# The opening of a two-layer hybrid streaming encoder: first input chunks taken by block and by quarter of the features, inverse roots copied to SBUF, half of the scaling on GpSimd

**Trace summary.** How to read it: one execution, slowest core, us unless ns; L and a number is a source line. 1 busy time by engine, 2 the same in 40 slices (tenths; PEclk the granted TensorE clock), 3 DMA queues, 4 the chain that set the end, 5 groups by cost and what they waited for, 6 DMA issues and landing times.

```text
span 1201.1 us, 17879 instructions
## 1 busy us (share of the span) xinstructions
PE 1155.9 (96%) x7230; PEld 1039.5 (87%) x7230; DVE 624.6 (52%) x1070; ACT 437.0 (36%) x768; POOL 58.3 (5%) x46
## 2 busy tenths in 40 slices
PE   4699999999999999999999999999999999999996
PEld 3589999999996677689999999999999757769996
DVE  4852332336548876663375233233554887666135
ACT  3452221222247544451165223122223845445122
POOL 1000001000000000002130000100000000000211
PEclk9899999999999999999999999999999999999998
DMA  9611120111123543274131211111103261106003
GB/s 332 246 64 46 35 63 23 36 44 58 34 82 127 171 149 115 71 281 150 47 109 43 75 35 35 51 37 36 57 10 105 86 221 44 44 12 251 1 27 132
DMA packets 71867, 107.69 MB, mean 90 GB/s; under 512 B 3952, under 2 KB 59376, under 8 KB 70512
## 3 DMA queue, kind: packets, MB, share of 16 engines
q1 hardware_dynamic: 71792, 106.67, 26.5%
HBM read 93.91 MB, written 11.70 MB: 88 GB/s over the span
## 4 chain that ended last, share of the span: by engine, by line
PE 88%; DVE 7%; ACT 3%; DMA 1%; issue 1%; SPq 0%; POOLq 0%; DVEq 0%; ACTq 0%
PE psum L898 56%; PE psum L1262 6%; PE psum L1317 5%; PE psum L1296 3%; PE psum L1331 1%; PE psum L889 1%; DVE h_lo L1800 1%; ACT rot L1462 1%; PE psum L1252 1%; DVE w_lo L1905 1%; PE psum L1313 1%; PE psum L1215 1%; PE psum L1251 1%; PE psum L1100 1%; PE psum L1272 1%; PE psum L1277 1%
## 5 line engine op out<-in xcount | busy, mean ns | idle before, releaser
L898 PE MATMUL psum<-h_hi,w_hi 128*128 128x384 f32 x1392 | 473.3, 340 | 14.3 <-DVE h_lo L1858 9.3
L898 PE MATMUL psum<-h_lo,w_hi 128*128 128x384 f32 x1392 | 466.1, 335 | 0.0
L898 PE MATMUL psum<-h_hi,w_lo 128*128 128x384 f32 x1392 | 466.0, 335 | 0.0
L898 PEld LDWEIGHTS psum<-h_hi,w_hi 128*128 128x128 f32 x1392 | 261.8, 188 | 21.0 <-DVE h_lo L1858 10.1
L898 PEld LDWEIGHTS psum<-h_hi,w_lo 128*128 128x128 f32 x1392 | 262.1, 188 | 0.5 <-issue 0.5
L898 PEld LDWEIGHTS psum<-h_lo,w_hi 128*128 128x128 f32 x1392 | 261.8, 188 | 0.0
L1905 DVE TENSOR_TENSOR w_lo<-raw,w_hi 128x1024 fp32r<-128x1024 f32 x61 | 77.3, 1268 | 202.7 <-ACT w_hi L1457 201.6
L1457 ACT ACTIVATE w_hi<-raw 128x1024 fp32r<-128x1024 f32 (+1 forms) x62 | 65.3, 1053 | 251.6 <-PE psum L898 173.8
L1317 PE MATMUL psum<-pT,ckv 128*128 128x512 f32 x144 | 74.1, 597 | 0.0
L1522 ACT ACTIVATE probs_p<-psum,nmax 128x128 f32<-128x128 f32 (+1 forms) x72 | 25.2, 362 | 120.8 <-DVE esink L1905 120.8
L1906 DVE SCALAR_TENSOR_TENSOR x<-psum,mod,x 128x768 f32<-128x768 f32 (+1 forms) x32 | 24.0, 751 | 68.7 <-PE psum L898 67.9
(11 more groups left out here) (238 smaller groups left out, 1456.1 us busy)
## 6 DMA issues: line engine op xcount, KB each, us to landing
raw<-in_w_in SPq DMA_DIRECT2D x18, 1024.0 KB, 5.3
raw<-in_w_mod SPq DMA_DIRECT2D x15, 1024.0 KB, 5.2
modw<-in_w_mod SPq DMA_DIRECT2D x8, 1024.0 KB, 14.1
raw<-in_w_out SPq DMA_DIRECT2D x10, 768.0 KB, 4.8
tab<-in_c_rope SPq DMA_DIRECT2D x6, 1152.0 KB, 5.1
x<-in_xT SPq DMA_DIRECT2D x3, 1536.0 KB, 9.5
x<-in_xT SPq DMA_DIRECT2D x2, 2304.0 KB, 10.7
x<-x_scratch SPq DMA_DIRECT2D x2, 2304.0 KB, 11.7
```

The source lines that it names most:

```text
L898: mm = pe.matmul(psum[:, bank, 0:BLK], w_[:, k, :], h[:, k, blk(n)], start=(k == 0 and i == 0), stop=(k == KD - 1 and i == 2))
```

**Timings so far.**

| | before |
|---|---|
| median of 3 runs | 1203.84 us |
| the profiled execution, its own time | 1202.9 us |
| span of its profile | 1201.1 us |
| PE busy | 1155.9 us (96%) |
| DVE busy | 624.6 us (52%) |
| ACT busy | 437.0 us (36%) |
| POOL busy | 58.3 us (5%) |
| chain that ended last, PE share | 88% |

**Reference program.**

```python
def rmsnorm(x, g):
    x32 = x.astype(jnp.float32)
    y = x32 * lax.rsqrt(jnp.mean(x32 * x32, axis=-1, keepdims=True) + EPS)
    return (y * g.astype(jnp.float32)).astype(x.dtype)

def hybrid_layer(x, c, pos, norm_g, w_mod, b_mod, w_in, conv_w, q_norm_g, kv_norm_g,
                 w_uq, w_ukv, swa_sink, w_out, past):
    B, T, _ = x.shape
    mod = jax.nn.silu(c) @ w_mod + b_mod
    shift, scale, gate = jnp.split(mod, 3, axis=-1)
    h = rmsnorm(x, norm_g) * (1.0 + scale[:, None]) + shift[:, None]
    z = h @ w_in
...
    out = jnp.concatenate([out_conv, out_mla, out_swa], axis=-1) @ w_out
    x = x + gate[:, None] * out
```

**Change tried.**

- The steps of one block by one half of the features become steps of one block by one quarter (two feature tiles): 12 of them, in the order of `FIRST`. Each wait of TensorE is for one quarter.
- VectorE modulates one feature tile of a quarter and ScalarE the other; in block 2 VectorE takes the samples and ScalarE both tiles of the prompt tokens.
- The spread inverse roots are copied by ScalarE from PSUM into `r_all` in SBUF. VectorE scales the first half of the features from there, GpSimd the second half.
- The sums and the spread of block 2 move behind the first modulation row and the first quarter. The second modulation row is cut in two, between quarters.
- The low parts of the weights are made after the first modulation, and the key chunk's last quarter is taken for all blocks after chunk 0 has ended.
- The loads of the first modulation's weights come ahead of the first weight pair.

```diff
@@ -136,6 +136,10 @@
 OWN_KEYS = CH + TS
+FIRST = [(0, 0), (0, 1), (1, 0), (1, 1), (2, 0), (2, 1), (0, 2), (1, 2), (2, 2), (0, 3), (1, 3), (2, 3)]
 def slot_of(j):
     g = GROUP_OF[j]
@@ -259,6 +263,7 @@
     ckv_c = [at(f"ckv_c{i}", a, [P, 2, 4, P]) for i, a in enumerate((X_AT, X_AT + 32256))]
     mix = at("mix", G_AT, [P, KD, NTOK])
     sq_0 = at("sq_0", G_AT, [P, NBLK, KD, BLK])
+    r_all = at("r_all", ZT_AT + 2048, [P, NTOK])
     raw = at("raw", RAW_AT, [P, 2, KD, 256])
     w_hi = [at(f"w_hi{s}", SPL_AT + 8192 * s, [P, KD, P], F32R) for s in range(2)]
     w_lo = [at(f"w_lo{s}", SPL_AT + 8192 * s + 4096, [P, KD, P], F32R) for s in range(2)]
@@ -387,8 +392,8 @@
     next_c = sg("next_modulation_copied", N_SHIFT_SCALE)
     mod_v = sg("modulation_ready", 1)
     h_smp = sg("h_sample_modulated", 2, -2)
-    hi_h = sg("h_hi_ready", 4 * NBLK, 4)
-    lo_h = sg("h_lo_ready", 4 * NBLK, 4)
+    hi_h = sg("h_hi_ready", 4 * NBLK, 4 * NBLK - 2)
+    lo_h = sg("h_lo_ready", 4 * NBLK, 4 * NBLK - 2)
     hi_w = sg("w_hi_ready", NSPLIT, 2)
     lo_w = sg("w_lo_ready", NSPLIT, 2)
     z_done = sg("chunk_summed", NSUM, 1)
@@ -458,7 +463,9 @@
     s_mean = sg("token_means_ready")
     s_rstd = sg("token_rstds_ready")
     s_bc = sg("token_rstds_spread")
+    s_rc = sg("token_rstds_copied")
     s_xr = sg("first_tokens_scaled")
+    s_xp = sg("first_tokens_scaled_by_pool")
     s_h = sg("first_tokens_modulated_by_vector")
     s_row = sg("first_modulation_rows_summed")
     s_rowc = sg("first_modulation_rows_copied")
@@ -550,6 +557,13 @@
     local_t = psum[:, 6:8, 2 * P:4 * P]
     local_v = psum[:, 6, 2 * P:4 * P]
+    def first_scaled(eng, n, q):
+        if q < 2:
+            eng.wait_ge(s_xr.sem, n + 1)
+        else:
+            eng.wait_ge(s_xp.sem, n + 1)
     with nc.Block() as block:
@@ -578,7 +592,7 @@
                         at_ = D * a + 512 * half
                         sp.dma_start(modw[half][i][:, :, a, :], src[:, 4 * i:4 * i + 4, at_:at_ + 512])\
                             .then_inc(s_modw[half][i].sem, 16)
-                    if (half, i) in ((0, 0), (1, 1)):
+                    if i == 1:
                         load_pair(0, half, half)
             sp.dma_start(tab[:], io["c_rope"][0]).then_inc(tab_in.sem, 16)
@@ -775,10 +789,25 @@
                 rstd_a(lane)
                 add_squares(lane, sq_b, KD)
-            for n in range(NBLK):
+            def first_root(n):
                 pool.wait_ge(s_mean.sem, n + 1)
                 ts = slice(3 * n, 3 * n + 3)
                 pool.tensor_tensor(rstd[:, ts], mean[:, ts], mhalf[:, ts], ALU.pow).then_inc(s_rstd.sem, 1)
+            def first_pool_scale(n):
+                pool.wait_ge(s_rc.sem, n + 1)
+                xs = x[:, 4:8, blk(n)]
+                pool.tensor_tensor(xs, xs, r_all[:, blk(n)].unsqueeze(1).broadcast_to([P, 4, BLK]), ALU.mult)\
+                    .then_inc(s_xp.sem, 1)
+            first_root(0)
+            first_root(1)
+            first_pool_scale(0)
+            first_pool_scale(1)
+            first_root(2)
+            first_pool_scale(2)
             for L in range(DEPTH - 1):
                 layer(L, False)
             layer(DEPTH - 1, True)
@@ -829,7 +858,7 @@
                 pe.wait_ge(s_add.sem, n + 1)
                 for part in range(2):
                     for i in range(3):
-                        mm = pe.matmul(psum[:, (0, 3, 4)[n], i:i + 1], sq_0[:, n, part, tile(i)], ones[:],
+                        mm = pe.matmul(psum[:, n, i:i + 1], sq_0[:, n, part, tile(i)], ones[:],
                                        start=(part == i == 0), stop=(part == 1 and i == 2))
                 mm.then_inc(s_sum.sem, 1)
@@ -837,7 +866,7 @@
                 pe.wait_ge(s_rstd.sem, n + 1)
                 for i in range(3):
-                    mm = pe.matmul(psum[:, (1, 2, 5)[n], tile(i)], rstd[:, 3 * n + i:3 * n + i + 1].broadcast_to([P, P]), ident[:],
+                    mm = pe.matmul(psum[:, 3 + n, tile(i)], rstd[:, 3 * n + i:3 * n + i + 1].broadcast_to([P, P]), ident[:],
                                    start=True, stop=True)
                 mm.then_inc(s_bc.sem, 1)
@@ -867,13 +896,12 @@
             first_sums(0)
             first_sums(1)
             first_spread(0)
-            first_sums(2)
             first_spread(1)
             pe.wait_ge(s_cT.sem, 1)
             first_row(0, 0)
-            first_spread(2)
             first_row(0, 1)
             first_turn(0)
+            first_sums(2)
             pe.sem_inc(z_done.sem, 1)
             def layer(L, last):
@@ -921,28 +949,37 @@
                 def layer_0_in():
-                    for n in range(NBLK):
-                        pe.wait_ge(lo_h.sem, n + 1)
+                    def quarter(n, q):
+                        pe.wait_ge(lo_h.sem, FIRST.index((n, q)) + 1)
                         for s in range(2):
-                            if n == 0:
+                            ks = range(2 * q, 2 * q + 2)
+                            if n == q == 0:
                                 pe.wait_ge(lo_w.sem, lo_w.at(0, s - 1))
                             if s == 0:
-                                products(0, [(n, n)], HALF_K[0])
-                            else:
-                                key_products(n, HALF_K[0])
-                            if (n, s) == (0, 1):
-                                first_row(1, 0)
-                                first_row(1, 1)
-                            elif (n, s) == (1, 0):
-                                first_turn(1)
+                                mm = products(0, [(n, n)], ks)
+                            elif q < 3:
+                                key_products(n, ks)
+                        return mm
+                    quarter(0, 0)
+                    first_spread(2)
+                    quarter(0, 1)
+                    first_row(1, 0)
+                    quarter(1, 0)
+                    first_row(1, 1)
+                    quarter(1, 1)
+                    first_turn(1)
+                    quarter(2, 0)
+                    quarter(2, 1)
                     for n in range(NBLK):
-                        pe.wait_ge(lo_h.sem, NBLK + n + 1)
-                        mm = products(0, [(n, n)], HALF_K[1])
-                        if n == 2:
-                            mm.then_inc(z_done.sem, 1)
-                        if n:
-                            key_products(n - 1, HALF_K[1])
-                    key_products(2, HALF_K[1]).then_inc(z_done.sem, 1)
+                        quarter(n, 2)
+                    for n in range(NBLK):
+                        mm = quarter(n, 3)
+                    mm.then_inc(z_done.sem, 1)
+                    for n in range(NBLK):
+                        mm = key_products(n, range(6, 8))
+                    mm.then_inc(z_done.sem, 1)
                 def first_in():
@@ -1396,6 +1433,11 @@
                     act.activation(sq_0[:, n, ks], x[:, ks, blk(n)], ACT.Square).then_inc(s_sq.sem, 1)
             act.wait_ge(s_cT.sem, 1)
+            def first_roots(n):
+                act.wait_ge(s_bc.sem, n + 1)
+                act.activation(r_all[:, blk(n)], psum[:, 3 + n, 0:BLK], ACT.Copy).then_inc(s_rc.sem, 1)
             def square_a(lane, k):
                 if k >= 3:
@@ -1411,17 +1453,17 @@
             def scaled_wait(lane, n, half):
                 act.wait_ge(scaled_x.sem, scaled_x.at(lane.layer, 3 + 2 * half + n if n < 2 else half + 1))
-            def first_modulate(lane, n, half):
+            def first_modulate(lane, n, q):
                 cols = slice(n * BLK, min(n * BLK + BLK, SEQ))
-                ks = slice(4 * half, 4 * half + 4)
-                act.wait_ge(s_modc.sem, half + 1)
-                act.wait_ge(s_xr.sem, NBLK * half + n + 1)
-                for k in (4 * half + 2, 4 * half + 3):
+                ks = slice(2 * q, 2 * q + 2)
+                act.wait_ge(s_modc.sem, q // 2 + 1)
+                first_scaled(act, n, q)
+                for k in (2 * q, 2 * q + 1) if n == NBLK - 1 else (2 * q + 1,):
                     ins = act.activation(x[:, k, cols], x[:, k, cols], ACT.Identity, bias=mod[:, 0, k, 0:1],
                                          scale=amul[:, k, 0:1])
                 lane.link(ins)
-                act.wait_ge(s_h.sem, NBLK * half + n + 1)
+                act.wait_ge(s_h.sem, FIRST.index((n, q)) + 1)
                 lane.link(act.activation(h_hi[:, ks, blk(n)], x[:, ks, blk(n)], ACT.Copy), hi_h)
             def modulate(lane, n, half):
@@ -1438,13 +1480,16 @@
                 lane.link(act.activation(h_hi[:, ks, blk(n)], scaled[:, ks, blk(n)], ACT.Copy), hi_h)
             before = Lane(act, -1, act_before)
+            first_roots(0)
+            first_roots(1)
             act.wait_ge(w_in[0].sem, w_in[0].at(0, 0))
             for c in range(2):
                 _, src, view = w_views(c, False)
                 before.link(act.activation(view(w_hi[c]), src, ACT.Copy), hi_w)
```

(72 more changed lines are left out.)

**Predicted.** The prediction took TensorE to bound the kernel nearly throughout, except in the opening, where it idles until the first `h_lo`. It summed 6 us from the earlier start and none from the rest to 1197.8 us, range 1194.8 to 1200.8.

**Outcome.** Change in run time: -0.2%.

| | before | after |
|---|---|---|
| median | 1203.72 us (13 runs) | 1200.47 us (13 runs) |
| ratio after/before | | 0.998, 95% interval 0.9972 to 0.9988 |
| span of the profile | 1201.1 us | 1198.2 us |
| PE busy | 1155.9 us | 1155.7 us |
| POOL busy | 58.3 us | 71.8 us |

The kernel is faster by 3.25 us where 6 us were forecast: the median is 1200.47 us instead of 1197.8. The ratio leaves out one of the 13 runs after, which took 6477.93 us for a reason that nothing on record shows. By the ratio the gain is 2.4 us and the time 1201.4 (1203.84 x 0.998), above the end of the range at 1200.8; its interval allows 1.4 to 3.4 us of gain. TensorE does the same work; what changed is when it can do it.

A forecast was written before the change was run, and what follows sets the result against it.

The forecast's parts named there:

- Where the time is bound: Whole kernel: TensorE bounds it nearly throughout except the opening; the stages behind simply shift.
- The row, then `amul` at 32.9 us: Opening: first modulation row ends near 30.6 us, nothing queues on VectorE after it, `amul` about 32.9 instead of 37.2.
- From `amul` to the first product: Opening: quarters halve each step, a weight rest (1.2) precedes VectorE's first `h_lo`; first product near 36.0, 6 us earlier.
- None from the rest: Behind the first product: no gain beyond the 6 us earlier start; chunk 0 ends 6 to 7 us earlier.
- VectorE keeps up, waits shorter and more frequent: After the first product: VectorE's 1.5 us per quarter roughly matches 1.74 of products; second half's two waits, 2.5 us, split up.
- From chunk 0's end to chunk 2: Fixed latency unchanged; chunk 2's wait of 1.23 us grows only by the key products now ahead of chunk 0's end.
- The way to the other side: Opening: GpSimd slows VectorE, twice the hand-overs starve TensorE at low clock, eating 6 us and one more: 1205 us; slower 0.03.

**Why the prediction was right in its direction and wrong in its size.**

**The main cause.** The kernel is 3.25 us faster by its medians (2.4 us by the ratio of 0.998) because TensorE's first product starts earlier, and it is not 6 us faster for two reasons. GpSimd's multiply holds up VectorE on the way to that product, which cost 0.86 us in the trace after. And the stretch from the first product to the last product of chunk 0 grew from 27.35 to 29.69 us, because the change put more work of TensorE into it. Counted from VectorE's first mean, which takes out the 0.51 us by which the tokens landed later in the trace after, the first product came 4.75 us earlier (23.35 to 18.60) and chunk 2 2.42 us earlier (55.05 to 52.63). The profile's span fell by 2.9 us; of what chunk 2's raw 1.91 us don't cover, most lies in the final norm, which the change doesn't touch.

**Where the time is bound: right.** The forecast said that TensorE is bound everywhere but in the opening, so that what is won there shifts the rest. TensorE's busy time is the same (1155.9 and 1155.7 us). Chunk 2 starts 1.91 us earlier by the trace's own zero, and the last projection product 2.19 us.

**The row, then `amul` at 32.9 us: the step that failed first.** The forecast let nothing stand between the first modulation row and `amul`, the factor that the first modulation needs. VectorE's queue was indeed clear, but GpSimd was multiplying beside it. In the trace after, `amul` was made at 34.19 us, because the add ahead of it took 1.08 us instead of 0.23 and ended as GpSimd's multiply did. Counted from the first mean, it was ready 0.98 us later than forecast (15.27 against 32.9 - 18.61 = 14.29). With VectorE reading the inverse roots from PSUM and nothing else changed, the kernel took 1198.9 us (ratio 0.9967, 0.9955 to 0.9978); the add took 0.23 us, `amul` came at 32.26 and the first product at 35.80, where 36.0 was forecast. That is 1.57 us earlier than in the changed kernel from the first mean on. 0.72 us of it is a modulation row that came earlier in that execution, and 0.86 us the collision; with the collision in place an early row gains nothing, as `amul` came at 15.07 us both for a row copied at 11.69 and for one at 12.34. The forecast did name GpSimd as a danger, at 3.7 us for a multiply (3.5 measured), but left it out of the sum.

**From `amul` to the first product: nearly right.** Quarters cut this way from 5.01 us (23.35 - 18.34) to 3.53 (18.60 - 15.07), 1.48 us where the forecast has about 1.7. With the first half of the features taken by halves again and the rest left as changed, the first product came 1.48 us later and the kernel took 1203.62 us, no better than before (ratio 1.0004, 0.9994 to 1.0013). With only VectorE's queue and the loads reordered in the kernel before, it took 1203.04 us (0.9999, 0.999 to 1.0009). So the quarters of the first half are needed, and that order without them gains nothing. Quarters without the new order were not tried.

**"None from the rest": the step that cost most.** The forecast passed the early start on one to one, 6 us at the first product and 6 to 7 us at the end of chunk 0. It gave no price to the work that the change moves behind the first product. TensorE waited for nothing from there to 54 us, so what was put into that part was paid. From the start of one piece to the start of the next, the traces give these differences:

| between the first product and the last of chunk 0 | before | after | more |
|---|---|---|---|
| block 2's inverse roots spread over the partitions | ahead of it | 1.13 | 1.13 |
| tiles of products for the key chunk, 18 instead of 16 | | | 0.70 |
| second modulation row, whole before, in two parts after | 3.59 | 3.73 | 0.14 |
| its turn | 0.36 | 0.52 | 0.16 |
| left over | | | 0.21 |
| the whole stretch | 27.35 | 29.69 | 2.34 |

The left-over is not split further. The waits for low parts, with the slower restart behind each, take 3.1 us in both kernels. The low clock isn't a term either. TensorE ran at its lower level of 1.2 GHz before its first product in both kernels, and it took 13 products in 4.33 us before and 12 in 4.15 after, where at full speed one starts every 0.173 us: about 2.1 us lost in both. But the spread falls into that time and takes 1.13 us, where with the second half by halves it met the full clock sooner and took 0.72. The row shows the loss too: its turn, on which the whole second half of the features hangs, starts 14.30 us behind the first product instead of 11.45, with 8 more products ahead of it. A run with that spread ahead of the first product had a shorter stretch (27.63 against 29.70 us), but a later first product, and no better time. So the table says where TensorE's time went; what each piece would give back if it were moved was not settled.

**VectorE keeps up, waits shorter and more frequent: right as to the form.** The two waits for a low part in the second half, 0.90 and 1.64 us on TensorE's own queue, became four of 0.40 to 0.52 us and one too short to be listed. The idle time of its weight loads is no shorter in sum, 3.5 us against 3.2, since the work in quarters fills ScalarE: in 12 us there it was busy for 10.1 us, against 8.2 before. With the second half in three steps again, and the key chunk's products in their old order, the kernel took 1201.11 us, 0.6 us more than the changed one, a difference within the scatter of the runs.

**From chunk 0's end to chunk 2: right.** 4.34 us after and 4.35 us before. The wait ahead of chunk 2 grew from 1.23 to 1.89 us, by the key products that moved.

**The way to the other side.** It had GpSimd slow VectorE and the finer steps starve TensorE, to 1205 us. The first half of it happened, for 0.86 us in the trace after. With GpSimd's scalings given back to VectorE the kernel took 1199.66 us (ratio 0.9966, 0.9954 to 0.9979) and chunk 2 started 1.06 us earlier than in the changed kernel. The second half did not happen: the kernels with coarser steps were no faster than the one with finer steps.

The Trainium skill's page "SBUF — State Buffer", section "Who interferes with whom", says that a VectorE `tensor_tensor` with both inputs in SBUF contends with GpSimd's reads, and that the one that comes second is blocked until the first has finished. By that rule the trace agrees: beside a GpSimd multiply of 3.49 us that started 0.03 us earlier, VectorE's took 5.08 us (3.49 and its own 1.76 make 5.25), and with one operand in PSUM it took 1.75.

**What to carry to other kernels.**

Before work is handed to GpSimd, look at what VectorE runs beside it, small instructions on the critical path too: moving one operand of VectorE's multiply back to PSUM was worth 0.9 to 1.6 us here, by when the modulation row was there, and without GpSimd's whole share chunk 2 started 1.06 us earlier. The longest collision is not the dear one: an add of 0.23 us that took 1.08 was on the path to the first product, a multiply that took 5.08 was not. When a start moves forward on a full engine, follow the engine's own queue to the point where the next stage hangs, and add what the change puts in between: of 4.75 us gained at the first product 2.42 us arrived. Finer steps paid where TensorE sat idle for its first input (1.48 us here); where the producers are nearly full, quarters and key order together brought 0.6 to 0.8 us.

**What the runs showed of the hardware.**

- Where both of VectorE's inputs lay in SBUF, VectorE and GpSimd took turns rather than sharing: 5.08 us for a multiply that takes 1.76 alone, beside one of 3.49; 1.08 us for an add of 0.23; 2.50 us for a low part of 0.96. VectorE's copy of the modulation row out of PSUM, beside the same GpSimd multiply, took its usual 0.42 us. The turns cost GpSimd as well: its two multiplies took 9.66 us instead of 6.88, and a root of 0.85 us took 1.76.
- An early start on TensorE can fall into its low clock: the clock read 0.50 from 38 to 41 us and 0.67 from 41 to 44, and products started every 0.32 us there, against 0.173 later on.
- The clock can fall again within the opening. In the three kernels with coarser steps (halves instead of quarters in the first half of the features, in the second, or in both) TensorE waited 1.8 to 2.4 us for a low part and started again between 56 and 60 us, and the granted clock of a stretch around or behind that wait was 0.57 to 0.82; the kernel before waited 0.90 and 1.64 us there and stayed at 1.00. In the trace of the changed kernel, with waits of up to 0.52 us, it stayed at 1.00. The fall costs only where no later wait hides it: in two of the three kernels the next block's products waited another 0.21 or 0.22 us anyway.
- The changed kernel's times scatter more than those of the kernel before: 4 of 12 runs took 1201.5 to 1203.7 us, with a mean clock of 0.990 or 0.991 against 0.993 to 0.994 in the others. Where the clock was low in them stays open.
